# Low parts of four of sixteen gate/up weight units: ScalarE negates the high part, a DMA from SBUF adds the weights

## The diff under test

In the gate/up duo items, units 0, 4, 8 and 12 of 16 (80 units in the two blocks) get their low part in another way. ScalarE first writes minus the high part into `wlo`, then the high part into `whi`, both from `raw`; GpSimd issues a DMA that adds `raw` to `wlo` in SBUF; VectorE skips the unit. Consumers wait for that DMA, and so does the next load into the same `raw` buffer. Some semaphores are merged to make room for three new ones.

```diff
+THROUGH_DMA = [0, 4, 8, 12]
...
+            off = None
+            if opnd == "x" and u in THROUGH_DMA:
+                off, moved = moved, moved + 1
...
+        split_by_dve = np.cumsum([un["off"] is None for un in units]).tolist()
+        by_dma = [j for j, un in enumerate(units) if un["off"] is not None]
+
+        def lo_ready(j):
+
+            n = units[j]["off"]
+            return (s_lo, split_by_dve[j]) if n is None else (s_off[n % 2], 16 * (n // 2 + 1))
...
+                    if units[j]["off"] is not None:
+                        act(slot(q)[1][:, 0:n], raw[:, j % NRAW, 0:n], scale=-1.0).then_inc(s_neg, 1)
                     act(slot(q)[0][:, 0:n], raw[:, j % NRAW, 0:n]).then_inc(s_hi, 1)
...
+                if units[j]["off"] is not None:
+                    return
                 on.wait_ge(s_hi, q + 1)
...
+            for j in by_dma:
+                n = units[j]["off"]
+                on.wait_ge(s_neg, n + 1)
+                e.dma_start(slot(j)[1], raw[:, j % NRAW, :], accum_op=ADD).then_inc(s_off[n % 2], 16)
...
-                    on.wait_ge(s_lo, j - NRAW + 1)
+                    on.wait_ge(*lo_ready(j - NRAW))
+                    if units[j - NRAW]["off"] is not None:
+                        on.wait_ge(s_hi, j - NRAW + 1)
```

More of the change, by code:

```diff
@@ L53, in item @@
         for u, k in enumerate(ks):
-            units.append(dict(item=it, u=u, ks=k, src=src[u], n=len(k) * ncols, seven=None))
+            units.append(dict(item=it, u=u, ks=k, src=src[u], n=len(k) * ncols, seven=None, off=None))
     def pairs(a, b):
@@ L60, in duo @@
         before = [it for it in items if it["kind"] == "duo"]
+        moved = sum(x["off"] is not None for x in units)
         it = dict(name=name, kind="duo", ks=pairs(0, KT), nc=CH, op=opnd, first=len(units), n=KT, d=len(before),
@@ L66, in duo @@
             seven = it["s0"] + sevens.index(p) if p in sevens else None
-            units.append(dict(item=it, u=u, ks=it["ks"][p], src=srcs[u % 2][p], n=2 * CH, seven=seven))
+            off = None
+            if opnd == "x" and u in THROUGH_DMA:
+                off, moved = moved, moved + 1
+            units.append(dict(item=it, u=u, ks=it["ks"][p], src=srcs[u % 2][p], n=2 * CH, seven=seven, off=off))
     def chunk(name, src, kind):
@@ L373, in build @@
         s_hi, s_lo = sem("s_hi"), sem("s_lo")
+        s_neg, s_off = sem("s_minus_hi"), [sem(f"s_lo_by_dma{i}") for i in range(2)]
         s_unit = sem("s_unit")
@@ L380, in build @@
         s_rsq, s_spread, s_RB = sem("s_rsq"), sem("s_spread"), sem("s_RB")
-        s_rot0, s_krot, s_qrot, s_rope = sem("s_rot_zero"), sem("s_krot"), sem("s_qrot"), sem("s_rope")
+        s_krot, s_qrot, s_rope = sem("s_krot"), sem("s_qrot"), sem("s_rope")
         s_thin, s_gs, s_dt = sem("s_thin"), sem("s_gs"), sem("s_dt")
-        s_spe, s_spx, s_spu, s_spl, s_al, s_aa = (sem("s_soft" + n) for n in ("_e", "_exp", "_u", "_ln", "_alog", "_aa"))
+        s_spd, s_spa, s_al, s_aa = (sem("s_soft" + n) for n in ("_dve", "_act", "_alog", "_aa"))
         s_sc, s_sx, s_pm, s_tr, s_pt, s_pv, s_fin = (sem("s_att_" + n) for n in ("score", "masked", "prob", "tr", "probT", "value", "done"))
@@ L394, in build @@
         s_mu, s_seg, s_me, s_mk, s_va, s_yrd, s_yg = (sem("s_ssd_" + n) for n in ("ua", "seg", "decay", "masked", "value", "read", "gated"))
-        s_lb, s_lbx, s_lbd = sem("s_lb"), sem("s_lb_exp"), sem("s_lb_done")
+        s_lb, s_lbx = sem("s_lb"), sem("s_lb_exp")
         s_fwn, s_zz, s_rsB = sem("s_fwn"), sem("s_y"), sem("s_rsB")
@@ L620, in unit @@
                         mm(o[0:120, :], flat2[:, kv, k, :], wh[:, kk, :], start=(k == 0), stop=(k == 15), skip=True)
-                        on.wait_ge(s_lo, q + 1)
+                        on.wait_ge(*lo_ready(q))
                         m = mm(o[0:60, :], flat2[:, kv, k, 0:60], wl[:, kk, :], start=False, stop=(k == 15), skip=True)
@@ L687, in duo_unit @@
                             m = three(ps[:, n0 + 2 * side + tb, :], x[kk][tb], [a[:, c0:c0 + 512] for a in w],
-                                      u < 2 and kk == 0, p == KT // 2 - 1 and kk == 1, (s_lo, q + 1))
+                                      u < 2 and kk == 0, p == KT // 2 - 1 and kk == 1, lo_ready(q))
                     m.then_inc(s_unit, 1)
@@ L699, in duo_unit @@
                         claim(*range(s0, s0 + 4))
-                    three(ps[:, s0, :], x[0][0], high, a, z, (s_lo, q + 1))
-                    three(ps[:, n0, :], x[1][0], low, False, False, (s_lo, q + 1)).then_inc(s_unit, 1)
+                    three(ps[:, s0, :], x[0][0], high, a, z, lo_ready(q))
+                    three(ps[:, n0, :], x[1][0], low, False, False, lo_ready(q)).then_inc(s_unit, 1)
                     return
@@ L705, in duo_unit @@
                 on.wait_ge(s_sxl, nx + 1)
-                three(ps[:, n0 + 2, :], sx[3], low, False, False, (s_lo, q + 1)).then_inc(s_unit, 1)
+                three(ps[:, n0 + 2, :], sx[3], low, False, False, lo_ready(q)).then_inc(s_unit, 1)
                 on.wait_ge(s_th, 2 * n + 1)
@@ L724, in first_unit @@
                 for k in range(2):
-                    for w, x, ready in ((wh, xhi, (s_xhi, k + 1)), (wl, xhi, (s_lo, 1)), (wh, xlo, (s_xlo, k + 1))):
+                    for w, x, ready in ((wh, xhi, (s_xhi, k + 1)), (wl, xhi, lo_ready(0)), (wh, xlo, (s_xlo, k + 1))):
                         on.wait_ge(*ready)
@@ L1571, in softplus @@
                 yield
-                on.wait_ge(s_spe, x)
-                act(e_, e_, ACT.Exp, scale=-1.0).then_inc(s_spx, 1)
+                on.wait_ge(s_spd, 2 * x - 1)
+                act(e_, e_, ACT.Exp, scale=-1.0).then_inc(s_spa, 1)
                 yield
-                on.wait_ge(s_spu, x)
-                act(r, u, ACT.Ln).then_inc(s_spl, 1)
+                on.wait_ge(s_spd, 2 * x)
+                act(r, u, ACT.Ln).then_inc(s_spa, 1)
             def gates():
@@ L1752, in forget @@
                 yield
-                on.wait_ge(s_lbd, 1)
+                on.wait_ge(s_lb, 2)
                 on.wait_ge(s_sg, n + 1)
@@ L2449, in softplus @@
                 mine()
-                tt(ee, v, u, MAX).then_inc(s_spe, 1)
+                tt(ee, v, u, MAX).then_inc(s_spd, 1)
                 yield
-                on.wait_ge(s_spx, x)
-                ts(u, ee, 1.0, ADD).then_inc(s_spu, 1)
+                on.wait_ge(s_spa, 2 * x - 1)
+                ts(u, ee, 1.0, ADD).then_inc(s_spd, 1)
                 yield
-                on.wait_ge(s_spl, x)
+                on.wait_ge(s_spa, 2 * x)
                 own.up(ts(u, u, -1.0, ADD))
@@ L2736, in lower_bounds @@
                 mine()
-                e.tensor_scalar(lbt[:, 1, :], lbt[:, 0, :], -1.0, 1.0, MUL, ADD).then_inc(s_lbd, 1)
+                e.tensor_scalar(lbt[:, 1, :], lbt[:, 0, :], -1.0, 1.0, MUL, ADD).then_inc(s_lb, 1)
             def forget(n, wait):
@@ L2932, in vector @@
             e.memset(zero, 0.0).then_inc(s_zero, 1)
-            e.memset(krot, 0.0).then_inc(s_rot0, 1)
-            e.memset(qrot, 0.0).then_inc(s_rot0, 1)
+            e.memset(krot, 0.0).then_inc(s_zero, 1)
+            e.memset(qrot, 0.0).then_inc(s_zero, 1)
             side = start_side()
@@ L3004, in rotated @@
             def rotated(dst, src, landed):
-                on.wait_ge(s_rot0, 2)
+                on.wait_ge(s_zero, 3)
                 for p0 in (0, 8, 64, 72):
```

## What the kernel has to compute

```python
v = rmsnorm(h, ffn_norm_w[l])
h = h + (jax.nn.silu(v @ w_gate[l]) * (v @ w_up[l])) @ w_down[l]        # first block, 2048 -> 5632 -> 2048
...
gate, up = jnp.split(h @ w_ffn_in[l], 2, axis=-1)                        # second block, the same sizes
x = x + rms_norm((jax.nn.silu(gate) * up) @ w_ffn_down[l], norm_ffn_post[l])
```

## Baseline

| what | value |
|---|---|
| time, median of 3 | 2510.36 us |
| span of the profiled execution | 2506.6 us |
| TensorE matmul busy | 2495.7 us (100%) |
| VectorE busy | 1958.2 us (78%) |
| ScalarE busy | 1363.3 us (54%) |
| GpSimd busy | 53.6 us (2%) |
| share of 16 DMA engines, main queue | 65.5% |

### Its profile

The page is one execution under the profiler, slowest core; times in us unless marked ns, Lnnn a source line. Parts: engine busy times, 40 slices in busy tenths (PEclk is TensorE's granted clock), DMA queues, the critical chain, the costliest instruction groups (busy, mean ns, idle before and its releaser), DMA issues.

```text
span 2506.6 us, 33781 instructions
## 1 busy us (share of the span) xinstructions
PE 2495.7 (100%) x13224; PEld 2077.6 (83%) x13224; DVE 1958.2 (78%) x2426; ACT 1363.3 (54%) x1766; POOL 53.6 (2%) x68
## 2 busy tenths in 40 slices
PE   9999999999999999999999999999999999999998
PEld 9878878888888888888888888888878888888887
DVE  6787777998899889776578554566689988998886
ACT  5575645555555555566455454534555545554553
POOL 0161000000000000000000000000000000000000
PEclk9999999999999999999999999999999999999999
DMA  8654557676757675776655556776576776677665
GB/s 306 182 161 125 169 164 236 214 252 202 235 185 252 196 241 180 242 225 219 192 171 169 166 173 192 227 252 216 178 259 209 236 227 206 205 235 226 204 204 188
DMA packets 175856, 521.38 MB, mean 208 GB/s; under 512 B 17297, under 2 KB 50321, under 8 KB 174385
## 3 DMA queue, kind: packets, MB, share of 16 engines
q1 hardware_dynamic: 175552, 519.07, 65.5%
q10 hardware_dynamic: 144, 0.15, 0.0%
HBM read 495.68 MB, written 23.07 MB: 207 GB/s over the span
## 4 chain that ended last, share of the span: by engine, by line
PE 95%; DVE 3%; ACT 1%; issue 1%; DMA 0%; DVEq 0%; ACTq 0%
PE ps L597 94%; PE ps L601 1%; DVE wlo L1927 1%; DVE scr L1927 1%; ACT whi L1313 1%; DVE h L1930 0%; DVE spare L1927 0%; DVE h L1927 0%; DMA raw<-in_gu 0%; DVE scr L1930 0%; DMA raw<-in_w_in 0%; ACT L1313 0%; ACT scr L1313 0%; ACT W L1313 0%; ACT h L1313 0%
## 5 line engine op out<-in xcount | busy, mean ns | idle before, releaser
L1927 DVE TENSOR_TENSOR wlo<-raw,whi 128x1024 fp32r<-128x1024 f32 x884 | 1032.6, 1180 | 449.4 <-ACT whi L1313 445.3
L1313 ACT ACTIVATE whi<-raw 128x1024 fp32r<-128x1024 f32 x884 | 882.9, 1019 | 614.9 <-PE ps L597 577.9
L597 PE MATMUL ps<-whi,xx 128*128 128x512 f32 x3488 | 1077.7, 390 | 0.0
L597 PEld LDWEIGHTS ps<-whi,xx 128*128 128x128 f32 x3488 | 651.6, 188 | 135.3 <-issue 1.4
L597 PE MATMUL ps<-wlo,xx 128*128 128x512 f32 x1744 | 679.7, 390 | 0.5 <-DVE wlo L1927 0.5
L597 PEld LDWEIGHTS ps<-wlo,xx 128*128 128x128 f32 x1744 | 327.3, 188 | 71.4 <-DVE wlo L1927 3.0
L597 PE MATMUL ps<-whi,hlo 128*128 128x512 f32 (+1 forms) x856 | 332.8, 389 | 0.1
L597 PE MATMUL ps<-wlo,hhi 128*128 128x512 f32 (+1 forms) x856 | 331.5, 387 | 0.3 <-DVE wlo L1927 0.3
L597 PE MATMUL ps<-whi,hhi 128*128 128x512 f32 (+1 forms) x856 | 331.4, 387 | 0.0
L597 PE MATMUL ps<-xx,whi 128*128 128x512 f32 (+1 forms) x1088 | 310.8, 372 | 0.6 <-ACT xx L1313 0.5
L597 PEld LDWEIGHTS ps<-xx,wlo 128*128 128x128 f32 x960 | 180.4, 188 | 37.2 <-DVE wlo L1927 0.3
(11 more groups left out here) (208 smaller groups left out, 1843.5 us busy)
## 6 DMA issues: line engine op xcount, KB each, us to landing
raw<-in_gu SPq DMA_DIRECT2D x352, 512.0 KB, 4.4
raw<-in_w_in SPq DMA_DIRECT2D x256, 512.0 KB, 4.0
raw<-in_dn SPq DMA_DIRECT2D x176, 512.0 KB, 4.3
raw<-in_w_out SPq DMA_DIRECT2D x32, 512.0 KB, 3.6
W<-blocks SPq DMA_DIRECT2D x128, 128.0 KB, 3.8
raw<-in_w_up SPq DMA_DIRECT2D x32, 512.0 KB, 4.3
raw<-in_w_o SPq DMA_DIRECT2D x32, 512.0 KB, 4.3
blocks<-h SPq DMA_DIRECT2D x16, 512.0 KB, 5.3
```

Source lines behind the costliest of these rows:

```text
L597: return e.matmul(o, l, r, start=start, stop=stop, skip_group_check=skip)
L1313: return e.activation(o, i, f, **kw)
L1927: return e.tensor_tensor(o, a, b, op)
```

## On the chip

The kernel now needs 6.0% more time.

With the change the kernel takes 2661.32 us (median of 4 runs, 2658.16 to 2670.87) against 2511.32 us before: a ratio of 1.0604, 95% interval 1.0584 to 1.0623, so some 150 us slower.

The account below looks back on a forecast made before the run. The prediction took TensorE to bound the kernel where the change acts; 2510 us plus 50 us of stalls gave 2560 us, less a little for VectorE's relief, so 2550 us, range 2507 to 2640.

Parts of the forecast that it names:

- Taking 80 subtractions off VectorE buys nothing: Feed-forward stretches: TensorE, busy 699.70 of 700 us, hardly waits for VectorE; removing 80 subtractions of about 1.2 us buys nearly nothing.
- The earlier start of ScalarE at unit 4: Unit 4 of an item: up to 1.8 us more for the DMA if relieved VectorE hands over the weight sums earlier.
- The 80 ScalarE copies fit into its idle time: Feed-forward stretches: 80 new ScalarE copies of about 1.06 us fit into its idle time, as ScalarE is 56% busy.
- The DMA has 5 us and needs 6: Unit 4: adding DMA issued near 952.1, low part wanted near 957.0, so 5 us; landing estimated at 6 us.
- a stall of 1 us at 56 units: TensorE stalls about 1 us at 56 of 80 units, those behind a pair of seven products; others have 2 us more.
- the one that was worked out: Unit 4 of one item, slots free near 949.2: ScalarE reaches it at 950.99, TensorE wants its low part near 957.0.
- more where it shares engines: Adding DMA's landing: above the estimated 6 us where it shares DMA engines that are already 70% busy; no size given.
- one extra pass of 1.7 us: Adding DMA must also read its destination: a second pass of 512 KB, 1.7 us of engine time over a 4.4 us load.
- 2640 us if the DMA engines saturate: Slow case for the whole kernel: 2640 us if DMA engines saturate; slower by over 0.2% had chance 0.63.

## Afterwards

### Why the prediction was right on the way and wrong on the size

The main cause of the 150 us: TensorE waits for low parts that adding DMAs (those that add the weights to the negated high part in SBUF) deliver too late, 105.3 us in 57 waits, where it had waited 0.8 us for VectorE's low parts; and behind such waits its clock was granted at half for 71.7 us, which costs some 31 us. The largest part that a single change took away is the addition: with the same DMA as a plain copy the kernel took 2578.24 us, 83 us less.

- *Taking 80 subtractions off VectorE buys nothing, as TensorE bounds these stretches.* Right: VectorE's busy time fell from 1958.2 to 1875.0 us and nothing got faster. The earlier start of ScalarE at unit 4 that was hoped for from this did come: with the copies alone, VectorE making every low part, ScalarE began that unit's copy 2.9 us before TensorE wanted the low part (median of 20 items), and in the changed kernel 4.6 us before, though TensorE's stalls gave it time too. It was not enough. VectorE itself came to wait 130.8 us for weights, against 6.5 us before, and 41.0 us where loads were not held behind the adding DMAs.
- *The 80 ScalarE copies fit into its idle time.* Wrong: with these copies alone, and VectorE making every low part, the kernel took 2533.63 us, 22 us more. Idle time of the engine was there, but the copy stands ahead of the high part, on which VectorE and then TensorE wait. This share need not add up with the others, as in the changed kernel VectorE skips those units.
- *The DMA has 5 us and needs 6, a stall of 1 us at 56 units, 50 us in all.* The mechanism was right, and the units too: 50 of the 57 waits, 93 of the 105 us, came at those 56. The size of a stall was off, and this is the step that failed: a stall was 1.8 us, since neither the 5 nor the 6 us held. At unit 4, the one that was worked out, the DMA landed sooner than forecast, after 4.5 us (median), but had only 3.2 us. The 5 us came from one item that is not typical: in the kernel before, ScalarE reaches this unit 5.8 us before TensorE's first product with its low part in that item and in three others of the 20, but only 3.6 us before it in the median. At units 8 and 12 the DMA had 6.5 and 6.4 us but took 8.3 and 8.9, because its first packet moved only 4.1 and 4.6 us after the issue, against 1.4 us at unit 4. This queueing behind loads was named ("more where it shares engines"), but not put into the sum. The addition itself was not priced too low: the sum took one extra pass of 1.7 us, and an adding DMA took 2.7 us of engine time, the same DMA as a plain copy 1.4 us.
- *The clock.* It was left out of the sum. Stalls of TensorE were priced at their length alone; with the clock they cost about 30% more (some 31 us on 105 us).
- *2640 us if the DMA engines saturate.* The time came out 21 us beyond this bound. Over 20 us with adding DMAs the engines are 0.60 to 0.95 busy, not saturated throughout, but for some microseconds they were: for the 31 adding DMAs that began over 3 us after their issue, load packets kept the engines over 90% busy from 1.4 us after the issue until the first packet.

The item behind the one that was worked out, in the kernel before: two rows of ScalarE, which reaches unit 4 at 994.68, and TensorE's first product with that unit's low part, 3.6 us later.

```profile
993.45 1.32 ACT L1313 ACTIVATE scr<-scr,sm 128x512 f32<-128x512 f32 x2
994.68 3.46 ACT L1313 ACTIVATE whi<-raw 128x1024 fp32r<-128x1024 f32 x4
...
998.31 0.39 PE L597 MATMUL ps<-wlo,xx 128*128 128x512 f32 x1
```

Two other explanations were tried. SyncE's order of loads is a part: letting two loads pass the one that waits for the adding DMA gave 2627.84 us, 33 us less. Holding the weight buffer until the DMA has landed is, net, a small one: an adding DMA from another source, with the buffer released at once, gave 2650.36 us, 11 us less. It took the waits at units 8 and 12 from 67.8 to 17.0 us, but those at unit 4 rose from 30.9 to 66.6 us, as the load that could then go at once shared the engines with the DMA that has the least time. And slack does not help in proportion: with the low products moved to the end of each unit, 1.36 us later, the kernel took 2650.55 us, since the median landing grew from 6.8 to 8.3 us; the DMAs began to move later, and why is not shown.

The Trainium skill bears on the price of the addition: "Collectives: The Full Stack", section "The bandwidth ceiling: the fold count and why AG ≠ RS ≠ AR", says of the ring collectives that ReduceScatter runs at half the rate of AllGather's copy since its add needs two source reads, not because the add costs cycles. For a kernel's own adding DMA the trace shows the same factor, 2.7 against 1.4 us of engine time for one DMA; no run here tells reads from adds.

### What to carry to other kernels

Where TensorE is busy 100% of a stretch, as here, taking work off another engine gains nothing, and a slower path for the same data can only lose. Compare its landing under the traffic of that stretch, place by place, with the time between when its input is ready and when the consumer wants it, and take that time from all items of the trace, not from one: 5.8 us in the item that was read were 3.6 us in the median. Price an adding DMA as two transfers (2.7 against 1.4 us here), and a stall of TensorE as its length plus what the lower clock behind it costs (some 0.3 us for each us here). A step that an engine has idle time for still costs where it stands ahead of something that others wait for.

### What the runs showed of the hardware

- The packets of 4 KB of the adding DMA took 328 ns each in the trace, those of the plain copy by the same queue 174 ns, those of the loads 159 ns (medians).
- GpSimd's issue takes 0.86 us for the adding DMA and 0.53 us for the plain copy. With little other traffic an adding DMA of 512 KB lands after 4.5 us, the plain copy after 2.9 us. The Trainium skill, "DMA: Bandwidth & Descriptors", section "Anatomy of one DMA — SWDGE (gpsimd) path", fits 2.0 us plus the bytes over 436 GB/s for a DMA on this path, which gives an estimate of 3.2 us for 512 KB. The plain copy comes near it, the adding one does not.
- The first packet of an adding DMA moved 1.4 us after the issue with few loads about; for the 43 where SyncE had issued three loads in the 4 us before it took 4.1 us in the median and 5.1 at most.
- Stretches of 20 us with one or two waits of TensorE on an adding DMA were granted between 0.83 and 1.00 of its clock; where TensorE ran on without a gap, in the same items of the same execution, it was 0.99 or 1.00.
